# Gated attention in a two-block model: output steps 0 and 1 of each head moved ahead of their old places on TensorE, ScalarE and VectorE

**Profiler page.** How to read it: one execution, slowest core, us unless ns; L and a number is a source line. 1 busy time by engine, 2 the same in 40 slices (tenths; PEclk the granted TensorE clock), 3 DMA queues, 4 the chain that set the end, 5 groups by cost and what they waited for, 6 DMA issues and landing times.

```text
span 2012.7 us, 27974 instructions
## 1 busy us (share of the span) xinstructions
PE 1994.2 (99%) x10644; PEld 1672.5 (83%) x10644; DVE 1053.4 (52%) x1576; ACT 958.9 (48%) x1641; POOL 1199.7 (60%) x955
## 2 busy tenths in 40 slices
PE   9999999999999999999999999999999999999998
PEld 7888899988877788899888779988897887777787
DVE  3184677642144436587632388778875244443321
ACT  4124445622244446355523386677675335554543
POOL 4445888875542225889865568788886442423342
PEclk9999999999999999999999999999999999999999
DMA  5233332333433312323333343434433421212131
GB/s 172 85 103 98 102 105 85 110 90 93 120 102 87 94 51 84 105 85 105 107 93 100 104 126 109 126 105 111 129 96 85 107 89 63 65 62 84 42 105 63
DMA packets 259573, 193.66 MB, mean 96 GB/s; under 512 B 9555, under 2 KB 247431, under 8 KB 259448
## 3 DMA queue, kind: packets, MB, share of 16 engines
q1 hardware_dynamic: 256188, 190.67, 31.8%
q10 hardware_dynamic: 3260, 1.28, 0.3%
HBM read 189.66 MB, written 2.27 MB: 95 GB/s over the span
## 4 chain that ended last, share of the span: by engine, by line
PE 57%; issue 23%; POOL 15%; ACT 2%; DVE 2%; DMA 1%; POOLq 0%; SPq 0%; ACTq 0%; DVEq 0%
POOL wlo L813 13%; PE bank L2624 12%; PE bank L2625 12%; PE bank L2626 12%; PE bank L2850 5%; PE bank L2851 5%; PE bank L2852 5%; PE bank L3232 1%; PE bank L3228 1%; PE bank L3196 1%; POOL f0aLo L849 1%; DMA rows<-cums 1%; DVE xc L2207 1%; POOL wlo L882 0%; DVE xC L2207 0%
## 5 line engine op out<-in xcount | busy, mean ns | idle before, releaser
L813 POOL TENSOR_TENSOR wlo<-raw,whi 128x512 fp32r<-128x512 f32 (+1 forms) x532 | 673.3, 1297 | 696.4 <-ACT whi L971 682.8
L971 ACT ACTIVATE whi<-raw 128x2048 fp32r<-128x2048 f32 (+1 forms) x131 | 233.0, 1779 | 306.9 <-PE bank L2626 298.2
L2624 PE MATMUL bank<-hHi,whi 128*128 128x512 f32 (+1 forms) x880 | 349.7, 397 | 1.0 <-DVE hLo L2535 0.9
L2626 PE MATMUL bank<-hHi,wlo 128*128 128x512 f32 (+1 forms) x880 | 341.5, 388 | 0.0
L2625 PE MATMUL bank<-hLo,whi 128*128 128x512 f32 (+1 forms) x880 | 341.2, 388 | 0.0
L2624 PE MATMUL bank<-whi,hHi 128*128 128x256 f32 (+1 forms) x640 | 219.3, 343 | 0.4 <-issue 0.3
L2626 PE MATMUL bank<-whi,hLo 128*128 128x256 f32 (+1 forms) x640 | 208.5, 326 | 0.0
L2625 PE MATMUL bank<-wlo,hHi 128*128 128x256 f32 (+1 forms) x640 | 208.3, 325 | 0.0
L834 POOL TENSOR_TENSOR wlo<-raw,whi 128x512 fp32r<-128x512 f32 x134 | 196.0, 1489 | 17.3 <-ACT whi L1138 17.3
L2624 PEld LDWEIGHTS bank<-hHi,whi 128*128 128x128 f32 x880 | 165.3, 188 | 40.8 <-issue 5.1
L2626 PEld LDWEIGHTS bank<-hHi,wlo 128*128 128x128 f32 x880 | 165.3, 188 | 34.7
(11 more groups left out here) (490 smaller groups left out, 4408.9 us busy)
## 6 DMA issues: line engine op xcount, KB each, us to landing
raw<-in_ssd_w_in SPq DMA_DIRECT2D x48, 512.0 KB, 5.0
raw<-in_ffn_w_gate SPq DMA_DIRECT2D x44, 512.0 KB, 4.8
raw<-in_ffn_w_up SPq DMA_DIRECT2D x44, 512.0 KB, 4.8
raw<-in_gla_w_in SPq DMA_DIRECT2D x40, 512.0 KB, 4.5
rows<-cums SPq DMA_DIRECT2D x64, 256.0 KB, 5.5
raw<-in_ffn_w_down SPq DMA_DIRECT2D x32, 384.0 KB, 3.4
raw<-in_attn_w_qkv SPq DMA_DIRECT2D x24, 512.0 KB, 4.3
raw<-in_conv_w_in SPq DMA_DIRECT2D x23, 512.0 KB, 4.4
```

The costliest lines, as they stand in the source:

```text
L813: ins = pool.tensor_tensor(wlo[s][:, part], raw[s][:, part], whi[s][:, part].bitcast(F32), ALU.subtract)
L971: act.activation(whi[s][:, 0:w], raw[s][:, 0:w], ACT.Copy).then_inc(w_hi, 1)
L2624: pe.matmul(dst, hi1, hi2, start=first, stop=False)
L2626: return pe.matmul(dst, lo1, hi2, start=False, stop=last)
```

**Old kernel.**

- median of 3 runs: 2014.81 us (2013.41 to 2014.96)
- span of the profiled execution: 2012.7 us
- TensorE (PE) busy: 1994.2 us, 99%
- GpSimd (POOL) busy: 1199.7 us, 60%
- VectorE (DVE) busy: 1053.4 us, 52%
- ScalarE (ACT) busy: 958.9 us, 48%
- chain that ended last: PE 57%, issue 23%, POOL 15%

**Computes.**

```python
def gla_scan(q, k, v, lg):
    def step(s, inp):
        qc, kc, vc, gc = inp
        cum = jnp.cumsum(gc, axis=1)
        qg = qc * jnp.exp(cum)
        kg = kc * jnp.exp(-cum)
        att = jnp.where(causal, jnp.einsum('blhk,bshk->bhls', qg, kg), 0.0)
        o = jnp.einsum('bhls,bshv->blhv', att, vc) + jnp.einsum('blhk,bhkv->blhv', qg, s)
        kd = kc * jnp.exp(cum[:, -1:] - cum)
        s = s * jnp.exp(cum[:, -1])[..., None] + jnp.einsum('bshk,bshv->bhkv', kd, vc)
        return s, o
    ...

def gla_mixer(u, w_in, w_gate, b_gate, onorm, w_out):
    q, k, v, z, gl = jnp.split(u @ w_in, [...], axis=-1)
    ...
    o = gla_scan(q, k, v, lg[:, :, 0]) + rev(gla_scan(rev(q), rev(k), rev(v), rev(lg[:, :, 1])))
    o = rmsnorm(o, onorm).reshape(bsz, seq, D_INNER) * jax.nn.silu(z.astype(f32))
    return o.astype(u.dtype) @ w_out
```

**Change tried.** On TensorE `outs(h, 0)` stands directly behind `increments(h, 2)`, ahead of the second half piece of step 0. `outs(h, 1)` follows that half piece in step 0 for heads 1 and 2, and stays in step 1 for heads 0 and 3, where `gla_piece(h, 0, 1)` is None. On ScalarE the copies `keep(h, 0)` and `keep(h, 1)` are put accordingly, and on VectorE the call of `states(h, 2)` goes from step 1 to step 0.

```diff
@@ ScalarE, head(h)
                         fill(h, n, 0)
+                        if n == 0:
+                            keep(h, 0)
                         fill(h, n, 1)
                         if h >= 2:
                             turned(h - 2, n)
-                        if n < 2:
-                            keep(h, n)
-                        else:
+                        if n == (1 if gla_piece(h, 0, 1) is None else 0):
+                            keep(h, 1)
+                        elif n >= 2:
                             squares(h, n)
                         if n == 0 and h < 3:
                             for d in range(2):
@@ VectorE, head(h)
-                        elif n == 1:
-                            states(h, 2)
                         if n == 0 and h < 3:
                             cumulate(h + 1)
                         if n == 0 and h:
                             head_inverse(h - 1)
+                        if n == 0:
+                            states(h, 2)
                         fill(h, n, 0)
@@ TensorE, head(h)
                         if n == 0:
                             increments(h, 2)
+                            outs(h, 0)
                         if n == 2 and h < 3:
                             scores(h + 1)
                         if gla_piece(h, n, 1):
                             projected(*gla_piece(h, n, 1))
                         if h >= 2:
                             turned(h - 2, n)
-                        outs(h, n)
+                        if n == (1 if gla_piece(h, 0, 1) is None else 0):
+                            outs(h, 1)
+                        elif n >= 2:
+                            outs(h, n)
```

**Predicted.** TensorE was taken to bound the kernel. Waits of about 2.1 us in head 1 and 1.7 us in head 2, with some 0.2 us restart each, sum to 2.3 + 1.9 = 4.2 us: 2019.0 us, range 2016.0 to 2020.6.

**Outcome.** The kernel needs nearly the same time, 0.35% more.

The changed kernel takes 2021.56 us (median of 6 runs, 2020.61 to 2023.11) where the kernel before, on the same chip, takes 2014.66 us (6 runs, 2013.41 to 2015.18): a ratio of 1.0035, with a 95% interval of 1.0024 to 1.0047. It is 6.9 us slower, and the forecast was 2019.0 us with a range up to 2020.6. The profiled execution has a span of 2021.4 us against 2012.7 before, 8.7 us more; it is the slowest of the six, so its trace shows somewhat more than the median has.

A forecast was written before the change was run, and what follows sets the result against it.

The forecast's parts named there:

- TensorE has no idle time to fill, so the move can bring nothing: TensorE, gated attention, 1660 to 1900 us: longest wait 0.6 us, so moving output steps forward cannot fill idle time.
- In heads 0 and 3 the output steps keep their places: Heads 0 and 3: one half piece per step, so the output steps stay where they were; no time given.
- Head 1 stands about 2.1 us, because the low part of the next unit does not come earlier with TensorE: Head 1, before step 2's first half piece: TensorE arrives at 1751.54, GpSimd's low part ends at 1753.63; about 2.1 us.
- A restart of about 0.2 us after each wait: TensorE, heads 1 and 2: some 0.2 us to restart after each wait, an estimate from the matmul rows.
- Head 2 stands 1.7 us, for the low part: Head 2, before step 2's first half piece: TensorE arrives at 1814.62, the low part ends at 1816.28; 1.7 us.
- The sum of 4.2 us is the whole loss: Heads 1 and 2: both waits with their restarts, 2.3 + 1.9 = 4.2 us, make up the predicted slowdown.
- Not slower if the split came sooner: ScalarE copies outputs earlier, splits the unit sooner, low part is in time: 2014.8 us; no separate chance given.

**Why the prediction was right in direction and main cause, and too low in size.**

The main cause of the 6.9 us: output step 1 of heads 1 and 2, some 3.4 us of matmuls, was the work that TensorE did between the half piece that ends one unit of weights and the half piece that opens the next. Taken away from there, it leaves TensorE standing, 2.01 us in head 1 and 2.81 us in head 2. With output step 1 alone put back the kernel took 2015.84 us, 1.5 us over the kernel before on its chip (2014.35) instead of 6.9 (2021.56 against 2014.66), and neither stall was left. The 95% interval of these 1.5 us includes zero; that kernel has one wait of 0.9 us, in step 0 of head 2, which the changed kernel does not have.

- *TensorE has no idle time to fill, so the move can bring nothing.* Right. Before the change its longest wait in this stretch was 0.6 us, and the matmuls are the same in number (10644).
- *In heads 0 and 3 the output steps keep their places.* Not quite: in head 3 output step 0 now stands ahead of the transposes of head 1's output. It cost nothing: from head 3's scores to the end of the profiled execution the kernel took 189.1 us before and 189.2 after the change.
- *Head 1 stands about 2.1 us, because the low part of the next unit does not come earlier with TensorE.* Right: 2.01 us of idle time, released by GpSimd's low part at 1757.24. The prediction had the split held by the step 0 copies and the gate factors. The step 0 copies in fact went ahead (to 1734.69 us); the step 1 copies took their place in front of the gate factors, so the split still started 0.59 us behind the end of the half piece that releases its buffer, against 0.54 before the change.
- *A restart of about 0.2 us after each wait.* About right: with the half clock kept away by filling the waits with matmuls, head 1 lost 2.29 us where the changed kernel waits 2.0, and head 2 2.99 where it waits 2.8. With ScalarE's copy of the transposes put ahead, in one execution without half clock, it was 2.26 for 2.0 and 1.76 for 1.6.
- *Head 2 stands 1.7 us, for the low part.* This term was mis-sized: 2.81 us. The low part alone would have given 1.6 to 1.7, and did so (1.6) when ScalarE's copy of the transposes was put ahead of the split. But in head 2 the next half piece also needs a bank that ScalarE frees by copying four transposes, and in ScalarE's queue that copy stands behind a 1.90 us split of a later unit. Before the change that copy ended under cover of output step 1's matmuls; without them it ended last. The prediction looked at one of the two waits that stand in front of this product.
- *The sum of 4.2 us is the whole loss.* This is the other step that failed: it took the clock for fixed. In the profiled execution TensorE's granted clock, 1.00 through each stall, was 0.50 for 3.4 us of the work behind it, that is 1.2 instead of 2.4 GHz. With both waits filled by matmuls that nobody uses, the clock stayed at 1.00, the profiled span fell from 2021.4 to 2018.4 us and the median from 2021.56 to 2020.04. The half clock cost 1.5 and 1.6 us in that execution; in the median of the changed kernel its share of the 1.2 us between 6.9 and 5.7 stays open. The two executions with the lowest mean clock, 0.997, are the slowest, but one with 0.999 took 2021.44, and the intervals (1.0024 to 1.0047, 1.0017 to 1.0037) overlap.
- *Not slower if the split came sooner.* It did not: it starts 0.59 us behind the half piece that releases its buffer, 0.54 before. Nor could it have: with output step 1 alone put back, ScalarE was free in head 2 and the split still started 0.25 us behind that half piece. By this, an estimate, a free ScalarE would have brought it forward by 0.3 us, where 2.0 were needed.

With head 2 at its true size and no half clock, the prediction's own sum would have been 2.3 + 3.0 = 5.3 us, near the 5.7 us that the kernel with filled waits lost. The range ended at 2020.6, 1.0 us below the result: the 1.1 us that head 2's wait was too short would have closed that.

**What to carry to other kernels.**

On an engine that never waits, an instruction can still be worth its place: it covers the latency of what stands behind it. Before you move work forward, look at the gap it leaves, and write down each semaphore that the next instruction there waits for, with the time at which each will be raised: the one that ended last before need not be the one that ends last when the cover is gone. And a stall of TensorE may cost more than its length, since the clock can fall behind it, as it did here in one execution behind stalls of 2.01 and 2.81 us.

**What the runs showed of the hardware.**

TensorE's clock fell to half behind waits of 2.01 and 2.81 us in a stretch in which it had otherwise been at work with no wait above 0.6 us, about 0.5 and 1.0 us after work had resumed, and came back 3.4 us later, while TensorE was at work. It does not fall every time: in the one execution with the copy put ahead of the split, waits of 2.0 and 1.6 us left it at 1.00, and the six executions of the changed kernel have mean clocks from 0.997 to 0.999. The Trainium skill, page "TensorE: Matmul & The Clock Gate", section "Part 1: The HAM clock gate (the "warmup" mystery)", says that the array's clock has these two levels and that TensorE's own activity decides between them. The trace agrees: 0.50 and 1.00 are the only levels that lasted, and the matmuls that filled the waits kept it at 1.00 in all nine executions as far as their means, 0.999, tell.

ScalarE took these instructions in the order of its program: the copy that freed the bank started at 1824.21, as the split in front of it ended, though the transposes that it reads had started at 1821.63 and took 0.6 us. The same page, section "Architectural detail: the array is 16× 32×32, not 1× 128×128", says of ScalarE's and VectorE's queues that they are strictly first in, first out. This trace agrees for ScalarE: putting the copy one place ahead took the stall from 2.81 to 1.6 us.
